# First diagonals between the two value groups, and the skewed bias table copied ahead of the first memory attention

**Profile.** The page is one execution under the profiler, slowest core; times in us unless marked ns, Lnnn a source line. Parts: engine busy times, 40 slices in busy tenths (PEclk is TensorE's granted clock), DMA queues, the critical chain, the costliest instruction groups (busy, mean ns, idle before and its releaser), DMA issues.

```text
span 2734.3 us, 31511 instructions
## 1 busy us (share of the span) xinstructions
PE 2686.4 (98%) x12431; PEld 2232.8 (82%) x12431; DVE 1033.0 (38%) x1334; ACT 948.3 (35%) x1285; POOL 1253.8 (46%) x620
## 2 busy tenths in 40 slices
PE   8989999999999999999999999999999999999998
PEld 6877888888888788888888888888888878888887
DVE  6875444122244364441221563411114246421212
ACT  4334543222233364432222422322223246422223
POOL 3644534444443365434444444444444447444442
PEclk9999999999999899999999999999999989999998
DMA  4641313323232114123323232233332312333231
GB/s 160 200 170 62 104 50 97 102 94 100 93 94 93 59 42 155 62 85 101 100 92 100 93 99 93 93 100 94 99 100 91 100 53 66 93 100 100 94 100 54
DMA packets 171438, 262.43 MB, mean 96 GB/s; under 512 B 16418, under 2 KB 80346, under 8 KB 170282
## 3 DMA queue, kind: packets, MB, share of 16 engines
q1 hardware_dynamic: 161018, 236.34, 27.0%
q10 hardware_dynamic: 10288, 24.26, 2.7%
HBM read 254.17 MB, written 11.61 MB: 97 GB/s over the span
## 4 chain that ended last, share of the span: by engine, by line
PE 95%; DVE 1%; POOL 1%; DMA 1%; ACT 1%; issue 0%; SPq 0%; ACTq 0%; DVEq 0%
PE ps L841 82%; PE ps L1032 3%; PE ps L991 3%; PE ps L924 2%; PE ps L1018 2%; PE ps L939 2%; POOL w_lo L684 1%; DMA stage<-in_conv_pw_w 1%; PE ps L996 0%; PE ps L744 0%; POOL prob L718 0%; DVE t L1586 0%; PE ps L958 0%; ACT w_hi L1117 0%; PE ps L818 0%
## 5 line engine op out<-in xcount | busy, mean ns | idle before, releaser
L684 POOL TENSOR_TENSOR w_lo<-stage,w_hi 128x1024 fp32r<-128x1024 f32 x444 | 1078.4, 2437 | 1274.1 <-ACT w_hi L1117 1274.0
L1117 ACT ACTIVATE w_hi<-stage 128x1024 fp32r<-128x1024 f32 x444 | 463.3, 1055 | 1146.1 <-PE ps L841 1110.8
L841 PE MATMUL ps<-h_hi,w_hi 128*128 128x512 f32 x1912 | 750.8, 393 | 8.3 <-POOL w_lo L684 8.3
L841 PE MATMUL ps<-h_lo,w_hi 128*128 128x512 f32 x1912 | 745.6, 390 | 0.0
L841 PE MATMUL ps<-h_hi,w_lo 128*128 128x512 f32 x1912 | 745.5, 390 | 0.0
L841 PEld LDWEIGHTS ps<-h_hi,w_hi 128*128 128x128 f32 x1912 | 360.0, 188 | 85.8 <-issue 11.8
L841 PEld LDWEIGHTS ps<-h_lo,w_hi 128*128 128x128 f32 x1912 | 360.1, 188 | 76.8 <-issue 2.4
L841 PEld LDWEIGHTS ps<-h_hi,w_lo 128*128 128x128 f32 x1912 | 360.0, 188 | 75.1
L841 PE MATMUL ps<-mid_hi,w_hi 128*128 128x512 f32 x992 | 386.0, 389 | 1.4 <-POOL w_lo L684 1.4
L841 PE MATMUL ps<-mid_hi,w_lo 128*128 128x512 f32 x992 | 385.9, 389 | 0.0
L841 PE MATMUL ps<-mid_lo,w_hi 128*128 128x512 f32 x992 | 385.9, 389 | 0.0
(11 more groups left out here) (235 smaller groups left out, 2851.1 us busy)
## 6 DMA issues: line engine op xcount, KB each, us to landing
stage<-in_ff_w SPq DMA_DIRECT2D x256, 256.0 KB, 2.9
stage<-in_ffn_w_gate SPq DMA_DIRECT2D x88, 256.0 KB, 2.8
stage<-in_ffn_w_up SPq DMA_DIRECT2D x88, 256.0 KB, 3.1
stage<-in_ffn_w_down SPq DMA_DIRECT2D x88, 256.0 KB, 3.0
stage<-in_conv_pw_w SPq DMA_DIRECT2D x48, 256.0 KB, 3.2
stage<-in_conv_w_in SPq DMA_DIRECT2D x48, 256.0 KB, 3.0
stage<-in_attn_w_qkv SPq DMA_DIRECT2D x48, 256.0 KB, 3.0
stage<-in_mem_wk SPq DMA_DIRECT2D x32, 256.0 KB, 3.1
```

Source lines behind the costliest of these rows:

```text
L684: pool.tensor_tensor(w_lo[:, slot], stage[:, slot], w_hi[:, slot].bitcast(F32), ALU.subtract).then_inc(tile_lo, 1)
L841: last = pe.matmul(ps[:, banks[n], 0:width], lhs, mov, start=k == 0 and m == 0, stop=k == 2 * tiles - 1 and m == 2)
L1117: act.activation(w_hi[:, slot], stage[:, slot], ACT.Copy).then_inc(tile_hi, 1)
```

**Starting point.**

| what | value |
|---|---|
| median of 3 runs | 2737.14 us (2734.16 to 2742.74) |
| profiled execution, time | 2736.11 us |
| profiled execution, span | 2734.3 us |
| TensorE busy | 2686.4 us, 98% |
| VectorE, ScalarE, GpSimd busy | 38%, 35%, 46% |
| granted clock of TensorE, mean | 0.985 |
| chain that ended last | PE 95%, DVE, POOL, DMA, ACT 1% each |

**Computes.**

```python
def conformer_conv(h, w_pw1, b_pw1, w_dw, b_dw, ln_g, ln_b, w_pw2, b_pw2):
    u = h @ w_pw1 + b_pw1
    a, gate = jnp.split(u, 2, axis=-1)
    u = a * jax.nn.sigmoid(gate)
    u = lax.conv_general_dilated(          # depthwise, 31 taps, causal
        u, w_dw[:, None, :].astype(u.dtype),
        window_strides=(1,), padding=[(CONV_WIDTH - 1, 0)],
        dimension_numbers=("NWC", "WIO", "NWC"),
        feature_group_count=D_MODEL) + b_dw
    u = jax.nn.silu(layernorm(u, ln_g, ln_b))
    return u @ w_pw2 + b_pw2

# memory_cross_attention, each layer
    k = (mem_n @ w_k).reshape(B, MEM_LEN, MEM_HEADS, MEM_HEAD_DIM)
    v = (mem_n @ w_v).reshape(B, MEM_LEN, MEM_HEADS, MEM_HEAD_DIM)
...
# dilated_branch, last layer
    bias = rel_bias[t5_bucket(jnp.clip(rel, 0) * dilation)]
    s = s + bias.transpose(2, 0, 1).astype(jnp.float32)
```

**Modification.**

`diag_hi_first` and `diag_lo_first` stood behind the second values group of layer 1. The first now stands ahead of the first values group and the second between the two. The step `skew` stood behind glu 1 and held a wait for the small table and the 5 MB copy; the wait stays there as `tables_out`, and the copy is issued ahead of the first memory attention.

```diff
@@ schedule
         turn_free=((t_ready, 0), (part_lo, -2)), mem_scaled=mem_scaled)
-    do("skew", {})
+    do("tables_out", {})
     taps(5)
     keys(1, 0, UNIT_A, free=((part_lo, 0),))
...
     glu(2, UNIT_C, UNIT_A, free=((t_ready, 0), (part_lo, -2)))
     taps(5)
+    do("diag_hi_first", {})
     values(1, 0, UNIT_B, free=((part_lo, 0),))
+    do("diag_lo_first", {})
     taps(7)
     values(1, 1, UNIT_C, free=((psum_read, -1),))
-    do("diag_hi_first", {})
-    do("diag_lo_first", {})
     taps(2)
...
     add("pw2", "mid", gain=gain("norm_mem_g"), bias="conv_pw2_b", since=KV["part_lo"])
+    do("skew", {})
     mem_attention(0, gain("norm_ff_g"))
@@ ScalarE
+        def tables_out():
+
+            act.wait_ge(g_out, 16)
+
         def skew():
 
 
-            act.wait_ge(g_out, 16)
             act.dma_start(skew_dram.rearrange("h (p n) -> h p n", p=P),
                           bass.AP(g_dram.tensor, 0, [[GCOLS, HEADS], [0, P], [1, GCOLS]])).then_inc(skewed, 16)
```

More of the change, by code:

```diff
@@ L1497, in _ @@
         schedule(b, dict(prologue=prologue, rows=rows, group=group, kv=kv, split_next=split_next, mem_rows=mem_rows, mem_turn=mem_turn, prep=prep,
-                         first_tiles=split_tiles, prep_all=prep_all, skew=skew, diag_hi_first=diag_hi_first, ln_sum=ln_sum, keys_out=keys_out_dma, keys_back=keys_back_dma, conv_pe=conv_pe,
+                         first_tiles=split_tiles, prep_all=prep_all, tables_out=tables_out, skew=skew, diag_hi_first=diag_hi_first, ln_sum=ln_sum, keys_out=keys_out_dma, keys_back=keys_back_dma, conv_pe=conv_pe,
                          ln_centred=ln_centred, ln_scaled=ln_scaled, gates_split=gates_split, gates_sum=gates_sum,
```

**Effect.** Run time stayed within half a per cent, down by 0.45%.

| what | before | after |
|---|---|---|
| median, 16 runs each | 2737.68 us (2734.16 to 2747.24) | 2727.98 us (2717.56 to 2733.54) |
| ratio after to before | | 0.9955, 95% interval 0.9943 to 0.9967 |
| profiled execution: time, span | 2736.11, 2734.3 us | 2729.32, 2727.5 us |
| TensorE busy, mean granted clock | 2686.4 us, 0.985 | 2690.3 us, 0.984 |

The change makes the kernel 0.45% faster: 9.7 us between the medians, 12.3 us by the ratio. The two profiled executions differ by 6.8 us.

The account below looks back on a forecast made before the run. The prediction took TensorE to set the end, with 95% of the chain of waits. It summed 5.4 us (keys) + 10.6 (glu 3) - 0.8 (new order) = 15.2 us, so 2722 us, range 2717 to 2730.

Parts of the forecast that it names:

- the sum: Whole kernel: 5.4 us at the keys plus 10.6 at glu 3, less 0.8 for the new order, 15.2 us.
- the late start of glu 2: Second keys group, layer 1: glu 2 began at 100.04 us, its matmuls could have ended at 97.7; loss 5.4 us.
- the hole in front of glu 3: After the second values group: TensorE idle 7.7 us while GpSimd waits for ScalarE, makes diagonals, then the first weight part.
- the slow matmuls behind it: Glu 3: the next 24 matmuls take 8.41 us against 5.47 at the full granted clock, 2.9 us more.
- The price of the order: Between the values groups: 2.8 us of diagonals on GpSimd leave a stall of about 0.8 us, too short to lower the clock.
- GpSimd's lead of 2.1 us over TensorE: At the first part of the second values group, GpSimd is 2.1 us ahead of TensorE, after five parts without a pause.
- no stall beside the memory projection: Copy's new place, beside the mem_wq0 loads: no stall expected; a stall as at the keys would give 5.4 us back.
- those of `mem_wq`: Copy's new place: the prediction had the copy run beside the mem_wq0 loads, without a stall.
- three reasons for no stall: Copy's new place: a tile used in 5.5 us instead of 2.9, 2 KB packets, over 15 us before anyone waits.
- Only what idles or slows TensorE counts: Whole kernel: the chain of waits is 95% TensorE; two such places lie where the change acts, losing 5.4 and 10.6 us.

**Why the prediction was right in its sum and 6 us off in the time.**

**What is the main cause of the gain.** Two holes on TensorE in the convolution stretch are gone. Up to the second pointwise product the profiled kernel is 15.4 us faster (265.82 against 281.18 us), and the prediction had summed 15.2. It forecast 2722 us, in a range of 2717 to 2730, and the changed kernel took 2727.98: longer stretches at the lower clock in later attentions, which the sum did not have, took back most of the 3 to 6 us that are missing (3 by the ratio, 6 by the median).

**The copy.** The prediction read the late start of glu 2 as the 5 MB memory-to-memory copy slowing the weight loads beside it, and put 5.4 us on it. With the copy alone moved, glu 2 began 5.4 us earlier, counted from the first keys matmul, and the kernel took 2731.65 us; with the diagonals alone moved, waits of 2.2 and 1.7 us were left at the keys group and in front of glu 2. Up to the second pointwise product the copy's move was worth 4.7 us on top of the diagonals'. Its share in the device time does not show: 2728.99 us with the diagonals alone moved, 2729.25 us with both, in runs beside them. The Trainium skill, page "DMA: Bandwidth & Descriptors", section "Queues, rings and completion order", says that each DMA engine takes turns between the queues it has work for. The trace of the kernel before agrees with it, though it does not show the turns themselves: the eight pointwise weight loads issued beside the copy took 10.6 us at the median, one of them 14.68, where the median of all those loads is 3.0.

**The diagonals.** It put 7.7 us on the hole in front of glu 3 and 2.9 us on the slow matmuls behind it. Both are gone: the group starts without a wait and its first 24 matmuls take 5.45 us instead of 8.41. With the diagonals alone moved, 10.65 us were gained up to the second pointwise product, and the kernel took 2728.99 us.

**The price of the order.** The diagonals now stand between two values groups, where GpSimd has to make them before the second group's weight parts. The prediction expected GpSimd's lead of 2.1 us over TensorE to fall short by 0.8 us; the stall was 0.65 us (1.0 us with the copy still beside it), and the clock did not fall.

**The copy's new place.** It expected no stall beside the memory projection. None came: TensorE was busy for 30.00 of 30.00 us while DMA moved 255 GB/s, though loads there took 6.6 us. The loads that met the copy were those of `mem_wo`, and not those of `mem_wq` as the prediction had it. It gave three reasons for no stall (slower use of a tile, 2 KB packets, loads far ahead); no run parts them.

**The step that failed.** The sum carried the 15.2 us unchanged to the end. "Only what idles or slows TensorE counts" was applied to the convolution stretch alone. About 650 us behind it, at the head of the first long attention, TensorE waits 5 us for a table, the granted clock falls to the lower level (1.2 GHz), and how long it stays there is not a constant. In profiles of six executions of five kernels without any filling of this wait, the attention took 103 us at a mean clock of 0.93, 107 at 0.89, 108 at 0.87, 113 at 0.83 (twice) and 118 at 0.80, with the same work in it. The changed kernel's attention begins 14.3 us earlier and took 113 and 118 us in its two profiles, against 108 in the one of the kernel before. With eight idle matmuls (1.84 us) more in the convolution the changed kernel took 2722.6 us (6 runs) instead of 2728.0 (16 runs). And with 40 idle matmuls in the wait of each of the two long attentions, in both kernels, the clock stayed at full in the first one, which took 99 us in both; the second still had 6.8 and 10.2 us at the lower clock and took 90.4 and 90.6 us, and the change was worth 14.0 us (2724.04 to 2710.04). So most of the 3 to 6 us that the plain kernels lack against the forecast were given back to the clock in the two long attentions. In the profiles of the two kernels with filled waits 15.2 us are gained up to the second pointwise product and 14.1 in the whole span; the 1.1 us between the two are lost ahead of the first long attention.

The Trainium skill, page "TensorE: Matmul & The Clock Gate", section "What's actually happening", says that the slow clock is the default and that activity releases it. The kernels with the matmuls in the wait agree with it for the first long attention, where activity through the wait kept the clock at 1.00. In the unfilled changed kernel activity did not release the clock soon: TensorE was busy for 10.00 of 10.00 us between 930 and 940 and between 940 and 950 us, and the clock stayed at 0.50.

```profile
930.00:940.00 10.00, 10.00 (x44) 8.70 (x43) 4.04 (x14) 4.19 (x10) 5.09 (x5) 0.50 0.08 28
940.00:950.00 10.00, 10.00 (x40) 8.79 (x39) 3.37 (x12) 3.44 (x10) 4.29 (x4) 0.50 0.08 26
```

**What stays open.** The low stretch of 3.4 us in the first memory attention costs about 1.1 us. It is in four of the five profiles with the copy moved and in none of the three with the copy in its old place, but the kernel with the eight idle matmuls has the copy moved and lacks it; whether the copy has a part in it was not tried. Why the shift of 1.8 us helps, and whether other shifts help or hurt, was not mapped. Why the first attention is longer in the changed kernel than before was not shown either, only that the difference is gone when the wait is filled. Neither half of the change was run with the waits filled, so what each is worth at the end is not known.

**What to carry to other kernels.**

A large copy that nobody needs for a long time belongs beside a stage that can spare it: here one that uses a weight tile in 5.5 us, with loads of 2 KB packets issued well ahead, had no stall, and one that uses it in 2.9 us lost 5.4 us. Before work is put between two groups, count the feeding engine's lead over the consumer: 2.8 us of work against a lead of 2.1 us cost 0.65 us, where the old place cost 10.6 (7.7 of waiting and 2.9 of slow matmuls). When a kernel has a wait that drops the clock far behind the change, a gain upstream is only compared fairly once that wait is filled or the granted clock of the runs is alike; here putting idle matmuls into the waits of the two long attentions was itself worth 14 us before the change and 18 us after it, most of it in the first one.

**What the runs showed of the hardware.**

- Once the clock had fallen in the 5 us wait of the first long attention, it came back after 13.7 to 47.8 us (six profiles), though TensorE was busy nearly all the time behind the wait. 40 matmuls of 256 columns in the wait kept it at full through that attention. In the second long attention the same filling did not: the clock fell for 6.8 us in the kernel before, and for 3.4 and 6.8 us in the changed one.
- The time of one program goes with its mean clock: the kernel before spreads over 16 us in 25 runs (2731.12 at a clock of 0.987 to 2747.17 at 0.982), the kernels with the filled waits over 4 us in 5 and 6 runs.
- Adding 1.84 us of matmuls made the changed kernel 5.4 us faster in the median (6 runs against 16, 2722.60 against 2727.98 us).
- Loads of 256 KB, of 3.0 us without it, took 10.6 us at the median beside the 5 MB copy at its old place, one of them 14.68, and 6.6 us at its new place.
